# A hybrid HGRN2/S5 decoder step: the HGRN2 recurrence in strips, conditioning pieces behind single projection units, and a table of weight buffers

### What is the reference?

```python
ada = (jnp.dot(jax.nn.silu(c), p['w_ada']) + p['b_ada']).astype(f32)
...
proj = jnp.einsum('btd,de->bte', h, p['w_in'])
q_raw, f_raw, i_raw, g_raw, u = jnp.split(proj, [D_HGRN, 2 * D_HGRN, 3 * D_HGRN, 4 * D_HGRN], axis=-1)
...
# HGRN2, chunks of 32 tokens, 4 heads, state 128 x 128
scores = jnp.einsum('bhtk,bhsk,bhtsk->bhts', qb, kb, decay)
o = (jnp.einsum('bhts,bhsv->bhtv', scores, vb)
     + jnp.einsum('bhtk,bhkv->bhtv', qb * jnp.exp(cum), state))
last = cum[:, :, -1:, :]
state = (jnp.exp(last[:, :, 0, :, None]) * state
         + jnp.einsum('bhsk,bhsv->bhkv', kb * jnp.exp(last - cum), vb))
...
o_h = (_rms(o_h) * p['hgrn_norm'].astype(f32).reshape(HGRN_HEADS, HGRN_DV)).reshape(bsz, t, D_HGRN)
o_h = o_h * jax.nn.silu(g_raw.astype(f32))
o_s, s_re_new, s_im_new = _s5_mixer(u, s_re, s_im, p)
mix = jnp.concatenate([o_h, o_s], axis=-1).astype(x.dtype)
x = x + (gate1[:, None, :] * jnp.einsum('bte,ed->btd', mix, p['w_out'])).astype(x.dtype)
# then x += gate2 * MoE(...): 32 experts, 2 per token, and a last modulated norm (w_ada_final)
```

### What does the change do?

- The pieces are used in a new order through the same four buffers, and a table (HOME) names the buffer of each piece; a piece waits for the one before it in its buffer.
- The first S5 block has five projection units beside it instead of four, so units 4 to 16 are through by the third block; one conditioning piece follows each of units 12 to 16. Gate units 17 and 18 and two more pieces stand in the last block. The remaining gate units and five pieces stand among the heads' keys; none is left in the tiles.
- HGRN2 tiles: the four chunks' state inputs of a tile are issued together, into four PSUM banks, each from its own 32 rows (state_inputs); VectorE updates the four states (ring of five states, three before); the products with the states follow together (out_state). The turning of a finished tile's output is issued later (turn_mix).
- The sample tile comes third (ORDER). Its eight samples are taken at once, two strips of 32 rows side by side, and the decay of its states is multiplied in by GpSimd.

The diff, cut; of the removed lines most are left out, since they stand in the functions above:

```diff
-        QhM = v3(HT + 3328, H, 4, NS)
+        QhM = v3(HT + 3328, H, NB, 32)
+        seq4 = at(HT + 4352, 4, NS)
         KhT = v2(EXT, TILES, DH)
-        Sr = [v2(EXT + 2560 + 512 * k, H, P) for k in range(3)]
+        STATES = 5
+        Sr = [v2(off, H, P) for off in (EXT + 2560, EXT + 3072, EXT + 3584, EXT + 7168, EXT + 7680)]
...
+        UB = (6, 7, 0, 3)
+        ORDER = (0, 1, PT, 2, 3)
...
-        pieces += [ada_rows(1, k) for k in range(4)]
-        pieces += [ada_rows(2, 0), cols(w_in, WCOL["g"])]
-        pieces += [ada_rows(2, k) for k in range(1, 4)]
-        pieces += [ada_rows(3, k) for k in range(4)]
+        pieces += [ada_rows(1, 0), cols(w_in, WCOL["g"])]
+        pieces += [ada_rows(1, k) for k in range(1, 4)]
+        pieces += [ada_rows(g, k) for g in (2, 3) for k in range(4)]
...
+        ADA_PIECE = [[0, 1, 2, 3], [8, 10, 11, 12], [13, 14, 15, 16], [17, 18, 19, 20]]
+        HOME = [0, 1, 2, 3, 0, 1, 2, 3, 0, 1, 2, 0, 2, 0, 2, 3, 0, 2, 3, 0, 2, 3, 1, 0]
+        before_in_slot = [[m for m in range(n) if HOME[m] == HOME[n]] for n in range(len(HOME))]
+        last_in_slot = [max(n for n in range(len(HOME)) if HOME[n] == s) for s in range(4)]
+        GORD = (PT, 0, 1, 2, 3)
...
-                    sp.wait_ge(*used_up(n - 4))
+                    sp.wait_ge(*used_up(before_in_slot[n][-1]))
...
+            pool.wait_ge(S["o_mm"], 3)
+            for h in range(H):
+                for half in range(2):
+                    ins = pool.tensor_tensor(S0[half][:, :, h, :], S0[half][:, :, h, :],
+                                             dls[:, h, 4 * half:4 * half + 4].unsqueeze(2).to_broadcast([P, 4, P]), ALU.mult)
+                ins.then_inc(S["s0_scaled"], 1)
...
-                unit = 4 + 4 * r + j
+                if j == 0 and r == 0:
+                    proj_cols(4)
+                unit = 5 + 4 * r + j
...
-                elif unit == 19:
-                    ada_group(1)
+                    if unit == 15:
+                        ada_group(1)
+                elif j % 2 == 0:
+                    proj_rows(17 + j // 2)
...
-            exponents(0)
-            for h in range(H):
-                for unit in ((17, 18), (19,), (20,), (21,))[h]:
-                    proj_rows(unit)
-                if h + 1 < H:
-                    exponents(h + 1)
-                else:
-                    ada_group(2)
...
+            exponents(0)
+            exponents(1)
+            proj_rows(19)
+            ada_group(2)
+            proj_rows(20)
+            keys_out(0)
+            exponents(2)
+            exponents(3)
+            proj_rows(21)
+            keys_out(1)
+            keys_out(2)
+            ada_group(3)
+            keys_out(3)
...
+                if r == SF - 1:
+                    out_gate(0)
...
+                else:
+                    out_gate(1)
...
-            mask(0)
-            for t in range(PT):
+            def states(t):
+                if t >= 1:
+                    dve.wait_ge(S["o_mm"], (0, 1, 2, 4)[t])
                 for j in range(4):
                     c = 4 * t + j
-                    dve.wait_ge(S["u_mm"], c + 1)
-                    new, old, U = Sr[(c + 1) % 3], Sr[c % 3], ps[6 + c % 2].rearrange("p (h v) -> p h v", h=H)
+                    dve.wait_ge(S["u_mm"], t + 1)
+                    new, old, U = Sr[(c + 1) % STATES], Sr[c % STATES], ps[UB[j]].rearrange("p (h v) -> p h v", h=H)
                     if c == 0:
...
+            def sample_operands():
+                link(tt(seq4, seqm[:, 0:4], seqm[:, 4:8], ALU.add))
                 link(dve.memset(QhM, 0.0))
                 for b in range(4):
-                    c = TS * (4 * half + b)
-                    ins = dve.tensor_copy(QhM[:, :, b, c:c + TS], qT[:, :, TP + c:TP + c + TS])
+                    dve.tensor_scalar(Vm[0:NS, b, :], V[0:NS, PT, :], seq4[:, b:b + 1], None, ALU.mult)
+                    ins = dve.tensor_copy(QhM.rearrange("p h (f b) n -> p h f b n", f=2)[:, :, :, b, TS * b:TS * b + TS],
+                                          qT[:, :, TP:NT].rearrange("p h (f n) -> p h f n", f=2)[:, :, :, TS * b:TS * b + TS])
                 ins.then_inc(S["vm_ready"], 1)
...
+            def sample_states():
                 for h in range(H):
-                    dve.wait_ge(S["us_mm"], 4 * half + h + 1)
-                    link(tt(S0h[:, :, h, :], S0h[:, :, h, :],
-                            dls[:, h, 4 * half:4 * half + 4].unsqueeze(2).to_broadcast([P, 4, P]), ALU.mult))
-                    ins = tt(S0h[:, :, h, :], S0h[:, :, h, :], ps[6 + h % 2].rearrange("p (b v) -> p b v", b=4), ALU.add)
-                    if h < H - 1:
-                        ins.then_inc(S["s_upd"], 1)
-                ins.then_inc(S["s0_new"], 1)
-            norm_o(PT)
+                    dve.wait_ge(S["us_mm"], h + 1)
+                    dve.wait_ge(S["s0_scaled"], h + 1)
+                    for half in range(2):
+                        S0h = S0[half][:, :, h, :]
+                        ins = tt(S0h, S0h, ps[UB[2 * (h % 2) + half]].rearrange("p (b v) -> p b v", b=4), ALU.add)
+                    ins.then_inc(S["s0_new"], 1)
...
+            mask(0)
+            states(0)
+            sample_operands()
+            mask(1)
+            states(1)
+            mean_o(0)
+            mask(2)
+            norm_o(0)
+            mean_o(1)
+            mask(3)
+            norm_o(1)
+            states(2)
+            mean_o(2)
+            mask(4)
+            norm_o(2)
+            sample_states()
+            states(3)
+            mean_o(3)
+            norm_o(3)
+            mean_o(4)
+            norm_o(4)
...
-                unit = 4 + 4 * r + j
+                if j == 0 and r == 0:
+                    proj_cols(4)
+                unit = 5 + 4 * r + j
                 if unit < 12:
                     proj_cols(unit)
                 elif unit < 17:
                     proj_rows(unit)
+                    if unit == 12:
+                        pe.wait_ge(S["proj_act"], 12)
+                    ada_piece(1 if unit < 16 else 2, unit % 4)
+                elif j % 2 == 0:
+                    proj_rows(17 + j // 2)
                 else:
-                    for k in ((0,), (1, 2), (3,))[unit - 17]:
-                        if k == 0:
-                            pe.wait_ge(S["proj_act"], 12)
-                        ada_piece(1, k)
+                    ada_piece(2, (j + 1) // 2)
 
...
-            for h in range(H):
-                if h == 0:
-                    pe.wait_ge(S["proj_act"], 17)
-                ada_piece(2, h)
-                if h == 0:
-                    proj_rows(17)
-                    pe.wait_ge(S["s5_Yout"], 2 * SF)
-                for unit in ((18,), (19,), (20,), (21,))[h]:
-                    proj_rows(unit)
-                if h == 0:
-                    pe.wait_ge(S["s5_finout"], 2)
...
+            proj_rows(19)
+            ada_piece(2, 3)
+            proj_rows(20)
+            ada_piece(3, 0)
+            pe.wait_ge(S["s5_finout"], 2)
+            turn_keys(0)
+            proj_rows(21)
+            ada_piece(3, 1)
+            turn_keys(1)
+            ada_piece(3, 2)
+            turn_keys(2)
+            ada_piece(3, 3)
+            turn_keys(3)
             pe.wait_ge(S["kh_out"], H)
...
+            def state_inputs(t):
+                for h in range(H):
+                    hs = slice(P * h, P * (h + 1))
+                    for j in range(4):
+                        js = slice(32 * j, 32 * j + 32)
+                        ins = mm(ps[UB[j]][:, hs], KhT[js, t, hs], V[js, t, hs], True, True)
+                ins.then_inc(S["u_mm"], 1)
+
+            def out_local(i):
+                t = ORDER[i]
+                r = ROWS[t]
+                pe.wait_ge(S["sc_mask"], i + 1)
+                if i >= 2:
+                    pe.wait_ge(S["o_norm"], i - 1)
+                for h in range(H):
+                    mm(ps[4 + i % 2][0:r, P * h:P * (h + 1)], sT[i % 2][0:r, h, 0:r], V[0:r, t, P * h:P * (h + 1)], h == 0, False)
+
+            def out_state(i):
+                t = ORDER[i]
+                pe.wait_ge(S["s_upd"], 4 * t + 3)
+                for h in range(H):
+                    for j in range(0 if t else 1, 4):
+                        ins = mm(ps[4 + i % 2][32 * j:32 * j + 32, P * h:P * (h + 1)],
+                                 qT[:, h, t * P + 32 * j:t * P + 32 * j + 32], Sr[(4 * t + j) % STATES][:, h, :], False, True)
+                ins.then_inc(S["o_mm"], 1)
...
+            def out_sample(i):
+                pe.wait_ge(S["vm_ready"], 1)
+                pe.wait_ge(S["s0_in"], 32)
+                for h in range(H):
+                    for b in range(4):
+                        for half in range(2):
+                            ins = mm(ps[4 + i % 2][32 * half:32 * half + 32, P * h:P * (h + 1)], QhM[:, h, 4 * half + b, :],
+                                     S0[half][:, b, h, :], False, True)
```

(148 more changed lines are left out.)

122 lines of the change are left out of this document (39 added, 83 removed).

### What did one profiled run look like?

One profiled execution on the slowest core, in us unless ns is written; L12 is line 12 of the kernel. 1 busy time (PEld: TensorE's weight loads), 2 busy tenths in 40 slices (PEclk: granted clock), 3 DMA queues, 4 the chain that ended last, 5 costly groups with the idle time before them and its releaser, 6 DMA issues.

```text
span 832.2 us, 8586 instructions
## 1 busy us (share of the span) xinstructions
PE 654.3 (79%) x3330; PEld 352.6 (42%) x3330; DVE 349.8 (42%) x868; ACT 162.4 (20%) x338; POOL 60.2 (7%) x96
## 2 busy tenths in 40 slices
PE   3569899999989899876999955988777677877600
PEld 2157677755443377554644324332232222322200
DVE  2269764746758434533455254111111111111277
ACT  3341202120246411201201030110011100110021
POOL 5000000100000200000100001010000100000100
PEclk9779999999999969977999995898999999999855
DMA  8980202020680395315961173779999999999163
GB/s 269 398 306 1 102 1 102 1 102 2 251 363 1 134 380 195 114 51 201 391 191 45 50 237 113 253 292 416 413 414 411 403 386 414 385 414 397 67 227 113
DMA packets 53403, 187.34 MB, mean 225 GB/s; under 512 B 7839, under 2 KB 12819, under 8 KB 45646
## 3 DMA queue, kind: packets, MB, share of 16 engines
q1 hardware_dynamic: 36614, 156.82, 48.6%
q10 hardware_dynamic: 10968, 18.72, 6.9%
q0 software_dynamic: 5776, 11.19, 4.2%
HBM read 176.83 MB, written 17.21 MB: 233 GB/s over the span
## 4 chain that ended last, share of the span: by engine, by line
PE 55%; DMA 20%; DVE 14%; SPq 5%; ACT 3%; issue 2%; ACTq 1%; DVEq 0%; POOLq 0%
PE ps L1535 51%; DMA sb<-in_moe_w_up 16%; DVE sb L923 9%; SPq L373 5%; PE ps L1602 3%; DMA sb<-in_x_sample 1%; DMA sb<-in_ssm_b_im 1%; DVE sb L1528 1%; ACT sb L623 1%; DMA sb<-y_rows 1%; DMA sb<-h_rows,sb 0%; DVE sb L1238 0%; DMA y_rows<-sb 0%; DVE sb L1264 0%; ACT sb L772 0%
## 5 line engine op out<-in xcount | busy, mean ns | idle before, releaser
L1535 PE MATMUL ps<-sb 128*64 128x512 f32 (+12 forms) x2946 | 600.9, 480 | 97.3 <-DMA sb<-in_moe_w_up 53.1
L1535 PEld LDWEIGHTS ps<-sb 128*64 128x64 f32 (+6 forms) x2946 | 304.4, 160 | 356.7 <-issue 245.8
L923 DVE TENSOR_TENSOR sb<-sb 128x32 f32<-128x32 f32 (+16 forms) x391 | 174.2, 489 | 73.4 <-PE ps L1535 28.5
L923 DVE TENSOR_TENSOR sb<-ps,sb 128x256 f32<-128x256 f32 (+6 forms) x69 | 28.9, 441 | 225.7 <-ACT sb L875 184.6
L875 ACT ACTIVATE sb<-ps 128x256 f32<-128x256 f32 x16 | 6.1, 384 | 172.6 <-PE ps L1535 172.6
L1602 PE MATMUL ps<-sb 128*128 128x128 f32 (+1 forms) x208 | 32.5, 307 | 9.1 <-DMA sb<-h_rows,sb 5.0
L1602 PEld LDWEIGHTS ps<-sb 128*128 128x128 f32 (+1 forms) x208 | 28.0, 199 | 27.1 <-issue 17.6
L550 POOL DMA_INDIRECT y_rows<-sb x16 | 16.2, 1014 | 234.0 <-DVE sb L1512 234.0
L1512 DVE TENSOR_SCALAR sb<-ps,sb 128x512 f32<-128x512 f32 x16 | 12.0, 751 | 44.9 <-PE ps L1535 44.9
L923 DVE TENSOR_TENSOR sb<-sb,ps 128x512 f32<-128x512 f32 (+1 forms) x40 | 17.8, 487 | 27.0 <-PE ps L1535 26.7
L1253 DVE SCALAR_TENSOR_TENSOR sb<-sb,ps 128x128 f32<-128x128 f32 x60 | 16.8, 344 | 22.5 <-PE ps L1535 22.5
(11 more groups left out here) (218 smaller groups left out, 274.7 us busy)
## 6 DMA issues: line engine op xcount, KB each, us to landing
sb<-in_moe_w_gate SPq DMA_DIRECT2D x64, 512.0 KB, 13.7
sb<-in_moe_w_up SPq DMA_DIRECT2D x64, 512.0 KB, 15.7
sb<-in_moe_w_down SPq DMA_DIRECT2D x32, 1024.0 KB, 11.2
sb<-in_w_ada SPq DMA_DIRECT2D x12, 2048.0 KB, 10.0
sb<-in_w_in SPq DMA_DIRECT2D x5, 2048.0 KB, 19.0
sb<-in_w_ada_final SPq DMA_DIRECT2D x4, 2048.0 KB, 17.1
sb<-in_w_out SPq DMA_DIRECT2D x2, 2048.0 KB, 9.2
sb<-in_x_prompt SPq DMA_DIRECT2D x4, 512.0 KB, 9.2
```

What stands on the lines that cost most here:

```text
L923: return dve.tensor_tensor(out, x0, x1, op)
L1535: return pe.matmul(out, lhsT, rhs, start=start, stop=stop, skip_group_check=True)
```

### How long did it take before?

| what | value |
| --- | --- |
| time, median of three (lowest to highest) | 834.68 us (834.57 to 837.28) |
| the profiled execution: its own time, its span | 833.92 us, 832.2 us |
| TensorE matmul busy | 654.3 us (79%) |
| VectorE busy | 349.8 us (42%) |
| ScalarE busy | 162.4 us (20%) |
| GpSimd busy | 60.2 us (7%) |
| last 32 us of the span (800 to 832) | TensorE 0 us busy, VectorE 25.8 us busy |
| chain that ended last, by engine | TensorE 55%, DMA 20%, VectorE 14% |

### What was expected?

TensorE and the VectorE steps it waits for were taken to set the time: S5 14 us later, tiles beginning near 290 as before and ending near 350 instead of 385; 834.7 - 33 = 802 us, range 790 to 820.

### Faster or slower?

Change in run time: -3.2%.

The new kernel took 808.04 us, median of four runs (806.15 to 810.03), against 835.06 us for the kernel before: a ratio of 0.968 with a 95% interval of 0.965 to 0.971, 27 us faster. The profiled execution took 808.42 us with a span of 805.5 us.

A forecast was written before the change was run, and what follows sets the result against it.

The forecast's parts named there:

- The forecast of 50 to 62 us for this stage: HGRN2 tiles, 95 us before: prompt tiles 9 to 10 us each, samples adding 12 to 20, ending near 350 instead of 385.
- bound by VectorE's chain of states: Prompt tiles: the states' chain on VectorE was to set the time of each, 9 to 10 us.
- S5 blocks, 14 us later: S5 blocks: 17 us of added unit and pieces, less some 3 us of idle time filled, so S5 ends near 249.
- Heads, "the tiles begin near 290, as before": Heads: two units and their pieces less stand there, VectorE and ScalarE set the pace, and the tiles begin near 290.
- Its term for the heads: Heads, at VectorE's and ScalarE's pace: some 18 us to the first head's keys and 7.5 us for each further one.
- the forecast's mark for the begin of the tiles: Kernel before: the HGRN2 tiles were taken to begin at 289 us.
- Loads and GpSimd in the sample tile: Sample tile: eight GpSimd products at 1.5 us each before the states; loads, 31 us to land before, perhaps late by some us.
- the danger: Sample tile: the states' load landing late, named within the strongest way to the other side, 840 us; slower had chance 0.05.
- Gains kept to the end: After the tiles: the experts' loads wait for the output projection's buffers, so what is gained ahead should be kept, 33 us.
- the pieces' matmuls in the tiles as 8 us of cost: HGRN2 tiles of the kernel before: 8 us of their time was counted as conditioning pieces.

### Why was the prediction right, and which term was off?

The forecast was 802 us with a range of 790 to 820; the kernel took 808.04 us instead of 835.06.

**Main cause of the gain: the HGRN2 tiles' narrow matmuls now run side by side, and the sample tile is done once instead of twice.** From the first scores to the end of the last tile the kernel before took 98.4 us and the new one 59.4. The state inputs, 32 rows each, kept TensorE busy for 6.5 us instead of 21.1, and the products with the states, 32 columns each, for 8.9 (the samples' included) instead of 18.5. In the second prompt tile, where the granted clock was 1.00 in both kernels, 32 records of state inputs kept it busy for 1.2 us instead of 4.6, so the gain is not one of the clock. With the matmuls of the prompt tiles put back into their old order, chunk by chunk, and everything else new, the kernel took 851.40 us: slower than the kernel before, though the granted clock fell with it (0.58 on average over the tiles, 0.73 in the new kernel), so the 43 us are not those of the order alone. With the sample tile alone in its new form the tiles ended 22 us earlier, and the kernel took 825.27 us. With all of the new tiles and the old placement of pieces and units it took 818.17 us, 17 to 18 us of the 27.

The forecast of 50 to 62 us for this stage was right in size, but not in its reason. It put a prompt tile at 9 to 10 us, bound by VectorE's chain of states. VectorE's state updates of one tile took 4.8 us, and waits for them made only 2.9 of the 20 us in which TensorE stood idle in the tiles; 11.4 us were waits for VectorE's normed outputs, before a tile can be turned or its bank used again.

**S5 blocks, 14 us later.** Right: one more projection unit and five conditioning pieces (2 MB of weights each, used by eight matmuls) ahead of the last block moved the end of S5 from 235.0 to 250.3 us. With this placement and the old tiles it stood at 249.3, with the old placement and the new tiles at 235.8.

**Heads, "the tiles begin near 290, as before".** This step failed: the first scores came at 301.1 us instead of 286.7. The forecast had the heads take 13 to 14 us less than before, to make up for the longer S5 stage, and they took 0.8 us less. Term by term the forecast missed by +1 us (S5), +13 (heads), -4 (tiles, 39 us saved and not 35) and -2 (the rest), 8 us together; it had itself the tiles end 35 us earlier and took only 33 off the time, which leaves the 6 us between 802 and 808.

Its term for the heads was 18 us to the first head's keys and 7.5 for each further one, 40.5 us to the last, set by VectorE and ScalarE. The last head's keys were turned 47.5 us after the end of S5 (250.3 to 297.8). VectorE came near the forecast: its last product was done at 292.1 us, 41.8 after S5. TensorE came 5.7 us behind it (VectorE's last product, then TensorE's turning of the last head's keys):

```profile
289.20 2.88 DVE L959 TENSOR_TENSOR sb<-sb 128x576 f32<-128x576 f32 x4
```

```profile
297.80 0.66 PE L1802 MATMUL ps<-sb 128*128 128x128 f32 x4
```

It had waited 5.86 us for ScalarE's copies of the second-last conditioning group, which stood behind the exponents of two heads; so the next piece came late, its buffer came free late, and the last piece, loaded into it, was waited for another 2.85 us, ahead of the last head's keys. With those copies moved ahead of the exponents, TensorE turned the last keys right behind VectorE's last product (292.4 and 292.2 us), the first scores came 5.4 us earlier and the kernel took 803.46 us. The other 6 of the 13 us are the way from the last head's keys to the tiles, which the sum left out. ScalarE's copy of the turned keys comes first, and the first scores stood 3.3 us behind the last turning (3.8 us before); and the forecast's mark for the begin of the tiles, 289 us, lay 2.6 us behind the first scores of the kernel before.

**Loads and GpSimd in the sample tile.** Both were put too high, and harmlessly: the states landed in 14.0 us instead of the 31.4 of before, and GpSimd's product took 1.03 us, not 1.5, and the eight were done at 333.0 us, 5.9 us before VectorE took up the samples' states. But the danger was real: with the new tiles and the old placement the load took 32.0 us and TensorE waited 13.2 us for it. The wait is longer than the 10 us by which the new placement is the faster one under the new tiles, so by the trace it can make up all of them; no run took this wait away alone.

**Gains kept to the end.** Right: from the end of the tiles to the end of the span it took 447.1 us before and 445.0 after.

**What the sum did not see: the new placement pays only with the new tiles.** The forecast took the pieces' matmuls in the tiles as 8 us of cost. With the new placement and the old tiles the kernel took 873.87 us, 38 us more than before. By the two traces the tiles began 14 us later and took 27 us longer, and what follows took 2 us less. The tiles, now without the pieces, ran at a granted clock of 0.50 almost throughout their prompt part (80 matmul records in 18.89 us). With eight useless matmuls of 512 columns put into each prompt tile the clock was 1.00 again from the second tile on (96 records in 12.28 us), and the time 845.17 us. The new tiles by themselves do not need the placement: with the old one they gained 17 to 18 us. The Trainium skill's page TensorE: Matmul & The Clock Gate, section What's actually happening, says that the throttled state is the default and that activity releases it; this pair of runs agrees, in that the added matmuls brought the clock back; yet the narrow matmuls without them, which by the trace kept TensorE busy for 15.00 of 15.00 us in two stretches and for 12.1 to 12.5 in the others, did not. The new tiles run at a mixed clock too (0.73 on average from 300 to 360 us, 0.91 before, where the pieces stood among them); what this costs them was not measured.

What stays open: how the 39 us of the tiles divide between prompt tiles and sample tile (22 us for the sample tile in the old surroundings leaves some 17, the matmuls of four pieces among them), because the parts do not add. Nor did a run part the order of the matmuls from the clock over the whole kernel.

### What carries over to other kernels?

When small matmuls use 32 rows or 32 columns of the array, issue four that differ in their strip back to back, each row strip into its own PSUM bank, rather than in the order in which a recurrence wants them; pay for it with a longer ring of states. Before moving dense work out of a stretch of small matmuls, look at the granted clock there: the dense work may be what keeps it up. And follow a moved piece of work to everything that holds its bank and its buffer, down to the copy that another engine makes in program order.

### What did the hardware show that was not expected?

- A stretch can be full of matmuls by the trace (15.00 of 15.00 us busy) and still have a granted clock of 0.50 (64 to 68 matmul records in 15 us). With the new placement and the old tiles the clock stayed at 0.50 to 0.61 for 90 us on end; with matmuls of 512 columns added among them it was 1.00 from 320 to 365 us (105 to 116 records in 15 us).
- Adding 32 matmuls to a kernel made it 29 us faster (873.87 to 845.17 us).
- Four matmuls in four different strips of 32 rows, one behind the other, took together about as long as one did by itself: at a granted clock of 1.00, 32 records of 283 ns each kept TensorE busy for 1.2 us, and for 4.6 us where the four heads of one chunk, all in the same strip, came one behind the other.
- The kernels with the old order of the matmuls varied more from run to run: 860.6 to 877.4 and 846.6 to 855.8 us at the half clock, but also 842.0 to 851.1 us with the extra matmuls, against 806.2 to 810.0 us of the new kernel. So the spread does not go with the half clock alone.
- The same load of the samples' states took 14.0, 31.4 and 32.0 us to land. In the two long cases it was asked for within 1.5 us of four pieces of 2 MB, in the short one 6 us after the last of the large loads; that this made the difference was not tested.
